# Attention heads taken in pairs, with value products on 64 columns each, in a two-layer diffusion backbone

## The chip, the cores and the metric

The kernel runs on one core of a Trainium2 chip. The metric is device time in microseconds (us) of one execution. Engines are named as in the profile: PE is TensorE, PEld its weight loads, DVE VectorE, ACT ScalarE, POOL GpSimd, SP SyncE, which issues most transfers.

## The reference, cut to what matters

512 latent tokens (a grid of 8 rows by 64 columns) and 256 context tokens, width 1024, go through two layers. Each layer is a mixer and a grouped-expert network. Layer 0 joins a bidirectional state-space scan with a neighbourhood attention (NA); layer 1 is a grouped-query attention (GQA). Everything is fp32. Both attentions have 16 heads of 64.

```python
# layer 0, NA, per grid row of 64 queries
s_lat = q_row @ k_blk.T * scale + bias      # window of all 8 rows x 16 columns, relative-position bias
s_lat = where(col_ok, s_lat, -inf)
s_ctx = q_row @ k_ctx.T * scale             # all 256 context keys
p = softmax(concat([s_lat, s_ctx]))
o = p[:, :nk] @ v_blk + p[:, nk:] @ v_ctx
# layer 0, context queries attend to the 256 context keys only
# layer 1, GQA: 16 query heads, 4 key/value heads, 512 queries, 768 keys
s = q @ k_all.T * scale
o = softmax(s) @ v_all
```

## The kernel before, in words

The kernel is a sequence of stages. In a stage every engine has its own instruction stream, written out by hand, and the streams are tied by semaphores; the next stage starts when all engines have left the one before. Weighted products ("product stages", `product_stage`) load fp32 weights into a ring of raw slots, ACT rounds each to a high part (L494), DVE takes the low part (L504), and PE makes three products of the parts (L1672).

Both attentions work in units: one head times 128 queries. Per unit PE makes the scores, DVE their maximum, ACT the exponent with its sum, DVE the scaling by the reciprocal, PE turns the probabilities by products with an identity, and ACT copies the turned ones out of PSUM. When all units of a head are copied, PE makes the value products, and their result is split into a high and a low part. A head's 64 channels lie in SBUF partitions 0 to 63 for an even head and 64 to 127 for an odd one, so a score product uses 64 rows of PE's array. An fp32 product shows as two records, each with its own weight load.

NA (`na_attention_stage`, from L1079) has 6 units a head, 4 latent and 2 context, 96 in all, in head order. A latent unit has two score products of 256 columns: 256 window keys (L1174) and 256 context keys (L1175); a context unit has the second only. Scores have four PSUM banks. PE runs: scores of unit i, value products of a head that is ready, then the turn of unit i-3 (L1183). DVE does the maximum of a latent unit in two passes, the context part (L1264) and the window part with the masked bias (L1267), and then the scaling (L1277) of the unit before. ACT does the exponent (L1223), the copy of unit i-3 (L1234) and the high part of the output (L1239); DVE the low part (L1281). The value products (L1194 context queries, L1198 context keys of latent queries, L1203 windows of 128 queries) take as weights the 128 columns of a pair of heads, of which the half that belongs to the head is used. POOL adds mask and bias for three column offsets per head (L1163) into two buffers. SP loads the bias of head h in 8 transfers (L1138) into one buffer; in its queue stand, in this order: the mask, the bias of head 0, 32 window loads of the values (L1147), one prefetched weight piece of the next stage (L392), and then the bias of heads 1 to 15, each when POOL is done with the one before.

GQA (`attention_stage`, from L1295) has 4 units a head, 64 in all, in head order. Scores are one product of 512 columns (L1330) and one of 256 (L1331) into two of four PSUM banks. PE runs: scores of unit n, value products of a ready head (6 key tiles of 512 columns in one go, L1349), the turn of unit n-2 (6 transposes, L1339). DVE: maximum (L1391), scaling (L1397) of the unit before, outputs (L1405, L1406). ACT: exponent (L1369) and copy (L1379) of unit n-2. The values are stored twice side by side, so that either half of the array's columns can be used. The output projection after it is a product stage with 2 raw slots, loaded during the attention, and 4 pairs of split slots.

Of the kernel before, what the change touches and what calls it, by code (L numbers as in the profile page):

```python
# [1078 lines left out]
def na_attention_stage(k, n, oT, prefetch):  # L1079

    nc = k.nc
# [7 lines left out]
    bias_in, bias_ok, mask_in, set_ok = k.sem("na_bias_in"), k.sem("na_bias_masked"), k.sem("na_mask_in"), k.sem("na_constants")  # L1091
# [7 lines left out]
    def is_lat(i):  # L1099
        return i % U < LT  # L1100
# [27 lines left out]
    with k.stage() as block:  # L1128

        @block.sync  # L1130
        def _(sp):
            def load_bias(h):
                if h >= 1:
                    sp.wait_ge(bias_ok, 3 * h)
                base = k.rpb_flat[0:1, 64 + h * 15 * 31 - QC:]
                for a in range(ROWS):
                    src = bass.AP(base.tensor, base.offset + 31 * a, [[1, QC], [31, ROWS], [1, WIDE]])
                    sp.dma_start(n["bias"][a * QC:(a + 1) * QC, :, :], src).then_inc(bias_in, 16)  # L1138
# [10 lines left out]
            for h in range(1, HEADS):  # L1149
                load_bias(h)  # L1150

        @block.gpsimd
        def _(pool):
# [3 lines left out]
            for h in range(HEADS):  # L1157
                pool.wait_ge(bias_in, 16 * ROWS * (h + 1))
                if h >= 2:
                    pool.wait_ge(mx_done, (h - 2) * U + LT)  # L1160
                for m, at in enumerate((BIAS_AT[0], BIAS_AT[1], BIAS_AT[3])):
                    mask = n["mask"][:, m * KC:(m + 1) * KC].unsqueeze(1).to_broadcast([P, ROWS, KC])
                    pool.tensor_tensor(n["masked"][:, h % 2, m, :, :], n["bias"][:, :, at:at + KC], mask, ALU.add)\  # L1163
                        .then_inc(bias_ok, 1)

        @block.tensor
        def _(pe):
            def scores(i):
                h, u = divmod(i, U)
                if i >= 4:  # L1170
                    pe.wait_ge(exp_done, i - 3)
                q = qT[rows_of(h), h // 2, u * P:(u + 1) * P]
                if is_lat(i):
                    pe.matmul(score_ps(i)[:, 0:HALF], q, window(h, u), start=True, stop=True)  # L1174
                pe.matmul(score_ps(i)[:, HALF:] if is_lat(i) else score_ps(i), q, kT[rows_of(h), h // 2, N_LAT:TOK],  # L1175
                          start=True, stop=True).then_inc(s_done, 1)
# [9 lines left out]
            def values(g):  # L1186
                h, is_ctx, last = groups[g]
                pe.wait_ge(pt_ok, last + 1)
                if g >= 2:
                    pe.wait_ge(o_ok, g - 1)  # L1190
                out = k.ps[:, 6 + g % 2, :]
# [1181 lines left out]
```

## Time and profile before

| | us |
|---|---|
| median of 3 runs | 3402.49 |
| lowest, highest | 3400.57, 3405.11 |
| the profiled execution | 3406.24 |
| span of its trace | 3404.5 |
| PE busy in the span | 2821.2 (83%) |
| DVE, ACT, POOL busy | 1875.3, 1546.4, 674.1 |

The span runs from the first to the last recorded instruction. Busy time of PE includes a product's latency, so a busy PE can still be far from its peak. The granted clock is given as a share of 2.4 GHz; it is 0.5 or 1.0 at any moment, and a value between is a mean over a stretch. Idle time is followed by what ended it.

### The profile page before, as it was taken

Reading aid. Unit: us, or ns where it says so; the run is one execution under the profiler, and the core shown is the slowest. Engines: PE = TensorE matmul, PEld = TensorE weight load, DVE = VectorE, ACT = ScalarE, POOL = GpSimd, SP = SyncE. Lnnn points to the kernel's source line nnn. Section 1 sums busy time; section 2 is a strip of 40 time slices with the busy share of each in tenths; the row PEclk is TensorE's granted clock in tenths of the full one; section 3 lists DMA queues with packets and bytes.
Section 4 is the critical chain, followed back from the end, with each engine's and each line's share of the span. In section 5 each row is a group of like instructions: output and inputs, shape, how many; then the busy total and the mean of one; then the engine's idle time right before and its main releaser. Section 6 shows DMA issues by size and latency. Waiting matters only on the chain. (4 is left out here: it accounts for less than half of the span.)

```text
span 3404.5 us, 31874 instructions
## 1 busy us (share of the span) xinstructions
PE 2821.2 (83%) x12326; PEld 2112.6 (62%) x12334; DVE 1875.3 (55%) x2116; ACT 1546.4 (45%) x1729; POOL 674.1 (20%) x300
## 2 busy tenths in 40 slices
PE   6969898759997988549999998277998459999993
PEld 2359575547884556438888886264445448888882
DVE  6841735433214554418777775635554358777773
ACT  5530331221113443108777775313443147777772
POOL 0000002010001110024545553000000035554441
PEclk9978856879997799759999999596998679999996
DMA  8930000112214111309999995400001349999992
GB/s 304 335 105 2 6 0 1 50 56 68 87 31 73 10 12 56 154 23 362 379 367 371 372 374 191 167 26 13 0 1 44 146 170 378 365 367 370 362 361 98
DMA packets 170678, 566.52 MB, mean 166 GB/s; under 512 B 52739, under 2 KB 67691, under 8 KB 121323
## 3 DMA queue, kind: packets, MB, share of 16 engines
q1 hardware_dynamic: 151455, 543.43, 43.6%
q0 software_dynamic: 19072, 21.05, 1.8%
q8 instruction: 99, 1.62, 0.2%
q14 instruction: 52, 0.43, 0.0%
HBM read 567.01 MB, written 43.53 MB: 179 GB/s over the span
## 5 line engine op out<-in xcount | busy, mean ns | idle before, releaser
L1833 ACT ACTIVATE expert_parts<-expert_raw 128x2048 fp32r<-128x2048 f32 x384 | 732.8, 1921 | 235.0 <-PE ps L1672 149.4
L1732 DVE TENSOR_TENSOR expert_parts<-expert_raw,expert_parts 128x2048 fp32r<-128x2048 f32 x320 | 731.4, 2321 | 98.4 <-ACT expert_parts L1833 98.4
L1672 PE MATMUL ps<-expert_parts,expert_rows_T 128*128 128x512 f32 x3072 | 746.7, 398 | 4.7 <-DVE expert_rows_T L1890 4.7
L1672 PEld LDWEIGHTS ps<-expert_parts,expert_rows_T 128*128 128x128 f32 x3072 | 574.8, 189 | 140.5 <-DVE expert_rows_T L1890 5.5
L1672 PE MATMUL ps<-expert_parts,expert_hidden_T 128*128 128x512 f32 x1536 | 366.0, 394 | 7.5 <-issue 7.5
L1672 PEld LDWEIGHTS ps<-expert_parts,expert_hidden_T 128*128 128x128 f32 x1536 | 292.2, 190 | 71.0 <-issue 7.9
L1732 POOL TENSOR_TENSOR expert_parts<-expert_raw,expert_parts 128x2048 fp32r<-128x2048 f32 x64 | 302.2, 4722 | 22.2 <-ACT expert_parts L1833 20.5
L363 PE MATMUL ps<-const,work 128*128 128x128 f32 x224 | 52.9, 416 | 197.3 <-DVE work L345 101.2
L1694 POOL DMA_INDIRECT pairs<-expert_rows,misc x64 | 98.2, 1534 | 550.0 <-ACT expert_rows L1853 550.0
L1688 POOL DMA_INDIRECT expert_rows<-rows,misc x64 | 179.9, 2811 | 44.0 <-PE ps L1776 32.7
L363 PEld LDWEIGHTS ps<-const,work 128*128 128x128 f32 x224 | 42.6, 218 | 207.9 <-DVE work L345 106.1
L1672 PE MATMUL ps<-mod_parts,cond_parts 128*2 128x512 f32 x576 | 137.2, 402 | 17.5 <-DVE mod_parts L504 17.5
L1391 DVE TENSOR_REDUCE misc<-ps 128x1 f32<-128x768 f32 x64 | 61.2, 956 | 133.1 <-PE ps L1331 132.9
L504 DVE TENSOR_TENSOR mod_parts<-mod_raw,mod_parts 128x2048 fp32r<-128x2048 f32 x48 | 109.8, 2291 | 28.2 <-DMA results<-in_b_mod_dram 14.4
L1672 PE MATMUL ps<-x_high,naqkv_parts 128*128 128x256 f32 (+1 forms) x512 | 124.1, 334 | 0.0
L1894 DVE TENSOR_TENSOR expert_hidden_T<-ps,expert_hidden_T 128x512 fp32r<-128x512 f32 x64 | 44.2, 691 | 145.0 <-ACT expert_hidden_T L1841 145.0
L1776 PE MATMUL ps<-const,expert_rows 128*128 128x128 f32 x512 | 68.2, 277 | 64.7 <-DMA expert_rows<-rows,misc 64.7
L494 ACT ACTIVATE mod_parts<-mod_raw 128x2048 fp32r<-128x2048 f32 x48 | 92.0, 1917 | 55.7 <-PE ps L1672 48.0
L1503 POOL MEMSET work<- 128x384 int32 x2 | 0.8, 417 | 584.4 <-issue 413.3
L1672 PEld LDWEIGHTS ps<-mod_parts,cond_parts 128*2 128x2 f32 x576 | 48.5, 84 | 105.6 <-issue 73.2
L1890 DVE TENSOR_TENSOR expert_rows_T<-ps,expert_rows_T 128x1024 fp32r<-128x1024 f32 x64 | 78.3, 1224 | 59.4 <-ACT expert_rows_T L1837 59.3
L1672 PE MATMUL ps<-xbc_x_high,xbc_parts 128*128 128x512 f32 (+1 forms) x384 | 95.2, 340 | 6.0 <-DVE xbc_parts L504 6.0
(327 smaller groups left out, 4682.2 us busy)
## 6 DMA issues: line engine op xcount, KB each, us to landing
expert_raw<-in_moe_w_gate_dram SPq DMA_DIRECT2D x128, 1024.0 KB, 6.5
expert_raw<-in_moe_w_up_dram SPq DMA_DIRECT2D x128, 1024.0 KB, 7.3
expert_raw<-in_moe_w_down_dram SPq DMA_DIRECT2D x128, 1024.0 KB, 7.9
mod_raw<-in_w_mod_dram SPq DMA_DIRECT2D x48, 1024.0 KB, 6.2
naqkv_raw<-in_ab_w_in_dram SPq DMA_DIRECT2D x24, 512.0 KB, 3.6
work<-pairs SPq DMA_DIRECT2D x20, 512.0 KB, 9.5
work<-mods SPq DMA_DIRECT2D x16, 512.0 KB, 7.4
xbc_raw<-in_ab_w_in_dram SPq DMA_DIRECT2D x12, 512.0 KB, 5.2
```

Source lines behind the costliest of these rows:

```text
L363: tr = pe.transpose(k.ps[:, 2 * (i % 2) + kk // 4, (kk % 4) * P:(kk % 4 + 1) * P], xn[:, i % 2, kk * P:(kk + 1) * P], k.ident)
L494: act.activation(slot(high_ring, c), slot(raw_ring, c), ACT.Copy).then_inc(hi_ok, 1)
L504: dve.tensor_tensor(slot(low_ring, c), slot(raw_ring, c), slot(high_ring, c).bitcast(F32), ALU.subtract).then_inc(lo_ok, 1)
L1391: dve.tensor_reduce(s[:, 1:2], scores_ps(n), AX.X, ALU.max, negate=True).then_inc(mx_done, 1)
L1672: mm = pe.matmul(out, stat[a], move[b], start=(first and i == 0), stop=(last and i == 2))
L1688: return pool.indirect_dma_start(out=dst, out_offset=None, in_=k.rows, in_offset=bass.IndirectOffsetOnAxis(ap=idx[:, 0:1], axis=0), bounds ...
L1694: return pool.indirect_dma_start(out=k.pairs, out_offset=bass.IndirectOffsetOnAxis(ap=idx[:, 1:2], axis=0), in_=src, in_offset=None, bound ...
L1732: return eng.tensor_tensor(r["low"][i % SPLIT], r["raw"][i % RAW], r["high"][i % SPLIT].bitcast(F32), ALU.subtract)
L1776: tr = pe.transpose(k.ps[:, 4 + kk // 4, (kk % 4) * P:(kk % 4 + 1) * P], r["xbs"][e % 2][:, kk * P:(kk + 1) * P], k.ident)
L1833: act.activation(r["high"][i % SPLIT], r["raw"][i % RAW], ACT.Copy).then_inc(hi_ok, 1)
L1890: dve.tensor_tensor(r["xT"][e % 2][1], x_ps, r["xT"][e % 2][0].bitcast(F32), ALU.subtract).then_inc(xT_ok, 1)
L1894: dve.tensor_tensor(r["hT"][1], h_ps, r["hT"][0].bitcast(F32), ALU.subtract).then_inc(hT_ok, 1)
```

## The change

The units of both attentions are taken in pairs: the same 128 queries of two neighbouring heads. In NA the order of units becomes (head 0, u), (head 1, u), (head 0, u+1) and so on; PE makes the scores of both, then turns two units. The value products of the two heads alternate, and each takes only its own 64 columns of weights and writes its own 64 PSUM partitions. Biases of two heads have a buffer each, and both first ones are loaded ahead of the value windows; POOL's sums wait per mask block. In GQA the values of a pair are spread over the four steps of the next pair: after the first turn of a step two products, after the second one. The turned probabilities have buffers for two pairs, the maximum of both units comes before both scalings, and the output projection gets 6 raw slots, loaded during the attention.

NA:

```diff
-    for h in range(HEADS):
-        groups += [(h, False, h * U + LT - 1), (h, True, h * U + U - 1)]
+    for h in range(0, HEADS, 2):
+        groups += [(h + a, False, h * U + 2 * LT - 2 + a) for a in range(2)]
+        groups += [(h + a, True, h * U + 2 * U - 2 + a) for a in range(2)]
+    def unit(i):
+        return i // (2 * U) * 2 + i % 2, i % (2 * U) // 2
...
@@ sync
             def load_bias(h):
-                if h >= 1:
-                    sp.wait_ge(bias_ok, 3 * h)
+                if h >= 2:
+                    sp.wait_ge(bias_ok, 6 * (h // 2 - 1) + 5 + h % 2)
...
             load_bias(0)
+            load_bias(1)
             sp.wait_ge(n["v_stored"], 16)
...
             prefetch(sp)
-            for h in range(1, HEADS):
+            for h in range(2, HEADS):
                 load_bias(h)
@@ gpsimd
-            for h in range(HEADS):
-                pool.wait_ge(bias_in, 16 * ROWS * (h + 1))
-                if h >= 2:
-                    pool.wait_ge(mx_done, (h - 2) * U + LT)
+            last_block = (0, 2, 3)
+            for h in range(0, HEADS, 2):
                 for m, at in enumerate((BIAS_AT[0], BIAS_AT[1], BIAS_AT[3])):
...
+                    for a in range(2):
+                        if m == 0:
+                            pool.wait_ge(bias_in[a], 16 * ROWS * (h // 2 + 1))
+                        if h >= 2:
+                            pool.wait_ge(mx_done, (h - 2) * U + 2 * last_block[m] + a + 1)
...
@@ tensor
             def scores(i):
-                h, u = divmod(i, U)
+                pair_of = (i, i + 1)
                 if i >= 4:
-                    pe.wait_ge(exp_done, i - 3)
+                    pe.wait_ge(exp_done, i - 2)
...
                 if is_lat(i):
+                    for j, qq in zip(pair_of, q):
+                        h, u = unit(j)
+                        pe.matmul(score_ps(j)[:, 0:HALF], qq, window(h, u), start=True, stop=True)
+                for j, qq in zip(pair_of, q):
+                    h, u = unit(j)
+                    pe.matmul(score_ps(j)[:, HALF:] if is_lat(j) else score_ps(j), qq, kT[rows_of(h), h // 2, N_LAT:TOK],
+                              start=True, stop=True).then_inc(s_done, 1)
...
             def values(g):
+                heads = [(groups[g + a][0], k.ps[a * HD:(a + 1) * HD, 6 + a, :]) for a in range(2)]
...
+                def own(v, h):
+                    return v[:, h * HD:(h + 1) * HD]
...
                         for j in range(2):
-                            mm = pe.matmul(out[:, u * P:(u + 1) * P], pair(n["v_window"][u][j], h),
-                                           pt[:, h % 2, j, u * P:(u + 1) * P], start=False, stop=(u == LT - 1 and j == 1))
+                            for h, out in heads:
+                                mm = pe.matmul(out[:, u * P:(u + 1) * P], own(n["v_window"][u][j], h),
+                                               pt[:, h % 2, j, u * P:(u + 1) * P], start=False,
+                                               stop=(u == LT - 1 and j == 1))
...
-            for i in range(N + LAG + 2):
+            for i in range(0, N + LAG + 5, 2):
                 if i < N:
                     scores(i)
-                while g < len(groups) and groups[g][2] <= i - LAG - 1:
+                while g < len(groups) and groups[g + 1][2] <= i - LAG - 1:
                     values(g)
-                    g += 1
-                if LAG <= i < N + LAG:
-                    turn(i - LAG)
+                    g += 2
+                for j in (i - LAG, i - LAG + 1):
+                    if 0 <= j < N:
+                        turn(j)
@@ vector, maximum
-                if u == 0:
-                    dve.wait_ge(bias_ok, 3 * (h + 1))
+                if is_lat(i) and u != 2:
+                    dve.wait_ge(bias_ok, 6 * (h // 2) + 2 * MASK_OF[u] + h % 2 + 1)
```

GQA, the new stage where it differs:

```diff
+            def scores(i):
+                if i >= 2:
+                    pe.wait_ge(exp_done, i)
+                for a, b in ((0, N_LAT), (N_LAT, TOK)):
+                    for j in (i, i + 1):
+                        h, u = unit(j)
+                        mm = pe.matmul(score_ps(j)[:, a:b], g["qT"][rows_of(h), h // 2, u * P:(u + 1) * P],
+                                       g["kT"][rows_of(h), h // 4, a:b], start=True, stop=True)
+                        if a:
+                            mm.then_inc(s_done, 1)
...
+            def values(h, kt):
+                if kt == 0:
+                    pe.wait_ge(pt_ok, h // 2 * 2 * U + 2 * U - 1 + h % 2)
+                    if h >= 2:
+                        pe.wait_ge(o_ok, h - 1)
+                mm = pe.matmul(k.ps[rows_of(h), 6 + h % 2, :], g["vd"][:, kt, h // 4, rows_of(h)], pt_of(h)[:, kt, :],
+                               start=(kt == 0), stop=(kt == NT - 1))
...
+            products = [(h + a, kt) for h in range(0, HEADS, 2) for kt in range(NT) for a in range(2)]
+            for m in range(N // 2 + U + 1):
+                if m < N // 2:
+                    scores(2 * m)
+                for a in range(2):
+                    if 1 <= m <= N // 2:
+                        turn(2 * m - 2 + a)
+                    if m > U:
+                        first = 3 * (m - U - 1) + 2 * a
+                        for h, kt in products[first:first + 2 - a]:
+                            values(h, kt)
@@ scalar
+            for i in range(N + 2):
+                if i < N:
+                    exponent(i)
+                if i >= 2:
+                    copy_turned(i - 2)
@@ vector
+            for m in range(N // 2 + U + 2):
+                done = m - 2 * U - 1
+                if done >= 0 and done % U == 0:
+                    for a in range(2):
+                        take(done // U * 2 + a)
+                if m < N // 2:
+                    for a in range(2):
+                        maximum(2 * m + a)
+                    for a in range(2):
+                        normalise(2 * m + a)
@@ layer_even, layer_odd
-    n["bias"] = k.rw[:, 20992:20992 + ROWS * WIDE].rearrange("p (r c) -> p r c", r=ROWS)
+    n["bias"] = k.overlay("na_bias", R3 + 7 * TOK, 2 * ROWS * WIDE).rearrange("p (s r c) -> p s r c", s=2, r=ROWS)
...
-                            rings(k, "gqaout", k.misc_at + 2560, 2, W, 4), k.xt_r)
+                            rings(k, "gqaout", k.results_at + NT * D, 6, W, 4), k.xt_r)
```

## Rows read from the trace of the kernel before

**Rows 1.** The page: PE's busy share and granted clock in 40 equal slices, in tenths.

```profile
PE   6969898759997988549999998277998459999993
...
PEclk9978856879997799759999999596998679999996
```

**Rows 2.** Busy time by stretch: us, PE, PEld, DVE, ACT, POOL, PEclk, DMA share, GB/s.

```profile
1020.50:1322.00 301.50, 252.36 (x1024) 160.53 (x1024) 156.28 (x576) 128.75 (x323) 36.01 (x50) 0.82 0.19 27
2333.00:2606.00 273.00, 248.48 (x832) 128.31 (x832) 126.77 (x224) 111.97 (x195) 0.00 (x0) 0.93 0.01 4
```

**Rows 3.** Timeline at NA's start: start us, us, engine, line, instruction, idle before.

```profile
1021.18 3.74 SPq L1138 DMA_DIRECT2D work<-rpb_flat  x8
...
1027.15 2.09 POOL L1163 TENSOR_TENSOR work<-work 128x256 f32<-128x256 f32 x3 [5.73 <-DMA work<-rpb_flat]
...
1049.22 2.09 POOL L1163 TENSOR_TENSOR work<-work 128x256 f32<-128x256 f32 x3 [19.98 <-DMA work<-rpb_flat]
...
1051.34 0.48 DVE L1264 CUSTOM_DVE_ANT_0 misc<-ps,misc 128x256 f32<-128x256 f32 x1 [13.60 <-POOL work L1163]
```

**Rows 4.** Timeline of PE in NA, a cold unit and a value burst.

```profile
1162.10 1.11 PE L1183 MATMUL ps<-const,negb 128*128 128x128 f32 x4
1163.14 1.22 PE L1174 MATMUL ps<-work 64*128 64x256 f32 x2
...
1165.14 3.31 PE L1198 MATMUL ps<-xt,work 128*128 128x512 f32 x4
1168.29 1.05 PE L1203 MATMUL ps<-xt,work 128*128 128x128 f32 x8
1169.18 0.61 PE L1203 MATMUL ps<-xt 128*128 128x128 f32 x4
```

**Rows 5.** The same view, one unit at full clock.

```profile
1177.85 0.70 PE L1174 MATMUL ps<-work 64*128 64x256 f32 x2
...
1179.50 0.70 PE L1174 MATMUL ps<-work 64*128 64x256 f32 x2
```

**Rows 6.** NA's wide value products: duration ns min/median/max, first and last start.

```profile
L1198 PE MATMUL ps<-xt,work x64: 592/824/1222, 1053.9 to 1315.9; 128*128 128x512 f32 x64
```

**Rows 7.** GQA, 2390 to 2570 us, by line: count, busy us, mean ns, idle before.

```profile
L1391 DVE TENSOR_REDUCE misc<-ps 128x1 f32<-128x768 f32 x46 | 43.9, 955 | 85.2 <-PE ps L1331 85.0
L1369 ACT ACTIVATE misc<-ps,misc 128x768 f32<-128x768 f32 x46 | 41.5, 901 | 54.7 <-DVE misc L1391 54.7
...
L1379 ACT ACTIVATE xt<-ps 128x768 f32<-128x768 f32 x45 | 36.1, 803 | 44.2 <-PE ps L1339 44.2
...
L1369 ACT ACTIVATION_READ_ACCUMULATOR misc<-ps,misc 128x1 f32 x46 | 8.9, 193 | 0.0
```

**Rows 8.** Timeline of PE in GQA: the last cold scores and the first value burst.

```profile
2356.21 2.07 PE L1330 MATMUL ps<-work 64*128 64x512 f32 x2
...
2359.06 7.11 PE L1349 MATMUL ps<-xt,work 128*128 128x512 f32 x12
```

**Rows 9.** Stretches of GQA, and one microsecond amid transposes, columns as in rows 2.

```profile
2333.00:2359.00 26.00, 25.19 (x52) 13.00 (x52) 9.19 (x16) 10.53 (x18) 0.00 (x0) 0.50 0.11 41
2363.00:2588.00 225.00, 207.08 (x746) 107.52 (x744) 110.93 (x196) 97.07 (x169) 0.00 (x0) 1.00 0.00 1
2362.00:2363.00 1.00, 1.00 (x2) 0.31 (x2) 0.00 (x0) 0.00 (x0) 0.00 (x0) 0.74 0.00 0
2182.00:2183.00 1.00, 0.00 (x0) 0.00 (x0) 1.00 (x1) 0.95 (x1) 0.00 (x0) 1.00 0.00 0
```

**Rows 10.** Timeline at the start of GQA's output projection.

```profile
2610.57 1.22 PE L1672 MATMUL ps<-gqaout_parts,gqa_o_high 128*128 128x512 f32 x2 [6.40 <-DVE gqaout_parts L504]
```

**Rows 11.** Timeline of PE where only transposes run.

```profile
2177.61 1.97 PE L363 MATMUL ps<-const,work 128*128 128x128 f32 x8 [61.55 <-DVE work L345]
2180.07 1.82 PE L363 MATMUL ps<-const,work 128*128 128x128 f32 x8 [0.49 <-DVE work L345]
```

More of the change, by code:

```diff
@@ L1196, in values @@
                 else:
                     for j in range(CT):
-                        pe.matmul(out, pair(n["v_ctx"][:, j, :], h), pt[:, h % 2, 2 + j, :], start=(j == 0), stop=False)
+                        for h, out in heads:
+                            pe.matmul(out, own(n["v_ctx"][:, j, :], h), pt[:, h % 2, 2 + j, :], start=(j == 0), stop=False)
                     for u in range(LT):
-                        if h == 0:
+                        if g == 0:
                             pe.wait_ge(v_in[u], 16 * 8)
@@ L1338, in turn @@
+            def turn(i):
+                pe.wait_ge(p_ok, i + 1)
+                if i >= 1:
+                    pe.wait_ge(pt_ok, i)
                 for kt in range(NT):
                     tr = pe.transpose(k.ps[:, 4 + kt // 4, (kt % 4) * P:(kt % 4 + 1) * P],
-                                      prob_of(n)[:, kt * P:(kt + 1) * P], k.ident)
+                                      prob[:, i % 4, kt * P:(kt + 1) * P], k.ident)
                 tr.then_inc(turned, 1)
-            def values(i):
-                h, last = groups[i]
-                pe.wait_ge(pt_ok, last + 1)
-                if i >= 2:
-                    pe.wait_ge(o_ok, i - 1)
-                for kt in range(NT):
-                    mm = pe.matmul(k.ps[:, 6 + i % 2, :], vv(h, kt), pt[:, h % 2, kt, :],
-                                   start=(kt == 0), stop=(kt == NT - 1))
-                mm.then_inc(pv_done, 1)
@@ L1353, in _ @@
-            i = 0
-            for n in range(N + 4):
-                if n < N:
-                    scores(n)
-                while i < len(groups) and groups[i][1] <= n - 3:
-                    values(i)
-                    i += 1
-                if 2 <= n < N + 2:
-                    turn(n - 2)
+            def values(h, kt):
[5 more added lines that the diff above has]
+                               start=(kt == 0), stop=(kt == NT - 1))
+                if kt == NT - 1:
+                    mm.then_inc(pv_done, 1)
@@ L1399, in take, with maximum, normalise @@
[L1399 to L1404 removed]
+            def maximum(i):
+                dve.wait_ge(s_done, i + 1)
+                dve.tensor_reduce(st[:, i % 4, 1:2], score_ps(i), AX.X, ALU.max, negate=True).then_inc(mx_done, 1)
+            def normalise(i):
+                s = st[:, i % 4, :]
+                dve.wait_ge(exp_done, i + 1)
+                link(dve.reciprocal(s[:, 3:4], s[:, 2:3]))
+                dve.tensor_scalar(prob[:, i % 4, :], prob[:, i % 4, :], s[:, 3:4], None, ALU.mult).then_inc(p_ok, 1)
@@ L1405, in take @@
+            def take(h):
+                dve.wait_ge(pv_done, h + 1)
+                hi, lo = [x[rows_of(h), h // 2, 0:N_LAT] for x in oT]
+                src = k.ps[rows_of(h), 6 + h % 2, :]
                 link(dve.tensor_copy(hi, src))
                 dve.tensor_tensor(lo, src, hi.bitcast(F32), ALU.subtract).then_inc(o_ok, 1)
-            i = 0
-            for n in range(N + 5):
-                if n < N:
-                    maximum(n)
-                if 1 <= n <= N:
-                    normalise(n - 1)
-                while i < len(groups) and groups[i][1] <= n - 4:
-                    take(i)
-                    i += 1
+            for m in range(N // 2 + U + 2):
[8 more added lines that the diff above has]
+                        normalise(2 * m + a)
```

133 lines of the change are left out of this document (53 added, 80 removed).

## The prediction, made before the changed kernel was run

> **What bounds the kernel now.** I read the page's forty slices first: TensorE (PE) is busy nearly everywhere, and the two attentions are slices 13 to 16 and 28 to 31, where its granted clock is not full throughout [rows 1]. The view by stretches puts the neighbourhood attention (NA) at 301.5 us, PE busy 252 of them at a mean clock of 0.82, VectorE (DVE) 156 and ScalarE (ACT) 129; the grouped-query attention (GQA) is 273 us, PE 248 at 0.93, DVE 127, ACT 112 [rows 2]. So PE is what ends most waits, and two things set it: how its records follow each other, and which of two clocks it has. A third cost stands at NA's start in the timeline: the first eight bias loads let the mask sums begin at 1027, the next head's bias lies behind 32 value-window loads on the SP queue, so POOL starts its sums at 1049.2, and DVE sits idle for 13.6 us until 1051.3 [rows 3].
>
> A unit is one head times 128 queries. Every fp32 product is two records on PE, and the second holds the first one's rows, so they run one after the other. In NA at 1.2 GHz (clock 0.5) a turn of four transposes takes 1.04 us from its start to the scores' start, and the four score records 2.00: 3.04 us a latent unit. The value burst begins with four 512-column records in 3.15 us, the clock rising inside it, and 128-column records afterwards follow each other by 0.11 us [rows 4]. At 2.4 GHz scores plus turn take 1.65 us a unit [rows 5]. The bare streams are 0.107 us for 128 columns, 0.213 for 256 and 0.427 for 512 at full clock (the first is 8 records in the 0.89 us from 1168.29 to 1169.18; the others are in proportion), double when cold [rows 4]. What is over, 0.36 warm and 0.5 cold, is the change from one shape of array to another and back, per unit. NA's period is (1315.9 - 1053.9)/15 = 17.5 us a head by the first and last record of 16 bursts, 35 a pair [rows 6]. DVE needs 156.3/8 = 19.5 a pair, ACT 16 [rows 2].
>
> **NA, part by part.** (a) Two heads' scores lie in different rows of the array (0-63, 64-127) and are now adjacent. No row of before has two such products next to each other, so I bound it: no overlap, 8 records of 0.213 warm (1.71 us for two latent units), as now; or complete overlap, 4 records (0.85). I take the middle that follows from records starting in order: A1; A2 with B1; B2 with A3; A4 with B3; B4: 5 slots, 1.07 us. A context pair takes 3 instead of 4. (b) Turns are unchanged in number. The shape changes twice for two units instead of four times. (c) Values: both heads of a pair now alternate, each on its 64 columns. The moving columns are the same, so a lone product costs what it did; overlap in the same order makes 4 records of 512 columns per head into 5 slots for two heads and 16 window records per head into 17 for two: 2.13 + 1.8 warm, 4.3 + 3.6 cold, against 7.0 and 13.6. The context values: 5 slots of 0.213, 1.07 against 1.7.
> Sum for a pair, cold: 4 latent steps of (2.13 + 1.71 + 0.5) = 17.4, 2 context steps of (1.28 + 0.85 + 0.5) = 5.3, values 8.4 and 2.6 with a change of shape each: 33.7 us. Warm: 9.1 + 2.9 + 4.6 + 1.4 = 18.0, which is under DVE's 19.5; with about 3 us in which DVE starves behind the burst I take 22.5. For the clock I take 0.8 as now, 60% of the time warm: 1/(0.4/33.7 + 0.6/22.5) = 26, rounded up to 26.5 for waits on copies.
> (d) Bias: load_bias(1) is moved ahead of the window loads. That is 8 more issues, 3.7 us of the SP queue by the row of the first eight [rows 3], ahead of the 32 window loads and the prefetch of one weight piece. First values are wanted only some 30 us later, so the windows' delay is covered. Unit 1 now needs the second head's bias: about 3 us of wait behind it on DVE, ACT and PE. The 13.6 us stall goes. The loads of heads 2 and 3 stand behind windows and prefetch, land about 1053 (the present next head's sums began at 1049.2 with 4 us less of issues ahead [rows 3]), and are needed about 1057: little cover, 0 to 5 us at risk. POOL waits per mask block, each freed early; its 48 sums (36 us of 301) stay hidden [rows 2].
> So: first maximum at 1028, 12 units cold at 2.3 (4.35 a step of two, and waits) plus 3 us of wait, burst over at about 1067; 7 pairs x 26.5 = 186; 6 us of tail: end at 1259 against 1321. **NA: -62 us.**
>
> **GQA, part by part.** Units are 7.83 us for two now (46 in 180 us), with the exponent 0.90, its accumulator about 0.19, the copy 0.80 and the maximum 0.96 [rows 7]. After: scores in the order A512, B512, A256, B256: 3 slots of 0.427 and 2 of 0.213 = 1.7 us instead of 2.56. Values lose their burst: a step of two units carries two products after one turn and one after the other: 3 + 2 slots of 0.427 = 2.13 instead of 2.56. That makes five changes of shape a step. The score banks are not doubled, and the new order is a loop: scores 1.9 with the last record's end, first maximum 0.96, exponent and accumulator 1.08, copy 0.80, second turn 0.65, one value product 0.85, changes of shape and semaphores 0.5: 6.75 us. Behind the second turn's wait for that copy stand the value product and the next scores; ACT reaches the copy only after the exponent. PE's own work is 5.1 + 1.0, hidden in the loop. DVE takes two outputs before a maximum every fourth step, which delays it by about 1 us: 7.0 us a step. Cold, PE's work leads: 3.4 + 2.56 + 4.27 + 1.3 = 11.5, with the takes 11.7.
> The stage starts cold. Before, scores and turns were dense for 26 us at 0.50 and only the first burst of full products, from 2359.06, brought the clock up at about 2362.5; it then stayed at 1.00 for 225 us [rows 8, 9]. After, values begin only at the sixth step: 5 cold steps of 8.0 (scores 3.4, 0.96, 1.08, 0.80, turn 1.28, changes 0.5) = 40 us, 1.5 more cold with values = 17, then 25.5 x 7.0 = 178, and 12 for the last turns, four value-only steps and takes: 247 against 273. **GQA: -26 us.**
> The output projection's 6 raw slots instead of 2 move four 512 KB loads into the attention, which moves next to nothing otherwise [rows 2]. Before, PE waited there 6.4 us for the first split pieces, which had been loaded [rows 10]; the later ones came in time. I cost it at nothing; the cover is PE's first two pieces, and without it a few us either way.
> Sum: -88 us. The profiled execution took 3406.2 around a span of 3404.5, 0.1% over the median of 3402.5; from the median I get **3314 us**.
>
> **A rule about the clock.** A run of two batches of eight fp32 transposes and nothing else, from 2177.6, brought the clock to 1.00 by 2182 [rows 9, 11], so I let the turns count toward it. The Trainium skill (TensorE: Matmul & The Clock Gate, "Part 4: PE-mode transpose") says that transposes do not count as PE activity in the same way; the trace speaks against it here. By that rule the GQA rival below would be likelier.
>
> **Rivals.** *No overlap* (the half columns then bring nothing, since a product costs its moving columns): GQA steps 7.85 warm and 14.1 cold, 284 us, +11; NA keeps the stall's end and the saved changes of shape, 31 a pair, -34. Result 3380. For: nothing of before shows two tiles at once. Chance 0.20.
> *Overlap from the first record*, B1 beside A1: warm GQA steps of 5.9, -22 us more, NA some -8 more: 3284. Against: records in these rows never start before the one ahead has streamed. Chance 0.08. The Trainium skill states that for products in different row groups (same page, "Part 3: Packing small matmuls": starts some 4 ns apart); no row of before shows it.
> *Warm throughout*: once up, the clock holds through either stage; NA 22.5 a pair, -90, GQA 230, -43: 3269. For: GQA held 1.00 for 225 us on half-row scores; against: NA's mean is 0.82 [rows 2]. Chance 0.12.
> *Slower: GQA stays at 1.2 GHz.* Its values are the only thing that raised the clock, and they are now cut into pieces of one and two products, with turns and scores between. Then 40 + 27 x 11.7 + 16 = 372, +99, and with NA at -62 the sum is +37: 3439. Each cold step costs 4.7, so it decides from about 20 cold steps of the 27. For: 26 us of dense cold work before any value [rows 8, 9]. Against: transposes alone raised the clock at 2182 [rows 9, 11], and both kinds now stand in every step. Chance 0.15.
>
> **How the numbers follow.** The forecast holds 0.45; it is the likeliest, so 3314. Its own range, over stalls and the share of cold time, is 3285 to 3345. To hold 8 in 10 the range reaches to both faster rivals and to no overlap: 3262 to 3390. The measurement can tell about 0.2% (7 us) from nothing. Slower is the last rival, 0.15; within 0.2% a no-overlap case that loses its rest, 0.03; faster 0.82.
>
> **What would show it.** The gaps from one head's score record to its partner's: 0 in a third slot if I am right, 0.21 or 0.43 us if not. DVE's wait on POOL near 1051 gone, about 3 us near 1030 instead. GQA steps near 7.0 us with ACT's copy as what ends the second turn's wait. The clock of GQA 0.50 until about 2385, then 1.00. A GQA clock of 0.5 behind that point, or PE busy time that has not fallen by a fifth in the two stages, would make the prediction wrong.

## The result, and the profile after

The changed kernel takes **3277.7 us** (median of 4 runs, 3274.9 to 3278.8) against 3403.8 for the kernel before beside it (4 runs, 3400.6 to 3409.5): a ratio of 0.9626, 95% interval 0.961 to 0.9643. That is 126 us less; the forecast was 88 us less. The profiled execution has a span of 3276.4.

The page of the changed kernel, busy share and granted clock of TensorE in 40 slices:

```profile
PE   6959899668997778539999998194887379999993
...
PEclk9979855889999889559999999595999589999996
```

Slices 13 to 15 (NA) and 28 to 30 (GQA) now hold a PE that is idle part of the time. The view by stretches, columns as in [rows 2]:

```profile
1020.70:1244.50 223.80, 155.21 (x1024) 97.25 (x1024) 164.66 (x576) 126.23 (x322) 35.49 (x50) 0.85 0.25 36
2259.00:2480.00 221.00, 175.22 (x832) 82.01 (x832) 129.92 (x224) 109.78 (x193) 0.00 (x0) 0.94 0.04 15
```

NA lasts 223.8 us instead of 301.5 (-78, forecast -62), GQA 221 instead of 273 (-52, forecast -26). The counts of PE's records are those of [rows 2], 1024 and 832, and their busy time fell by 97 and 73 us: the same products, side by side. VectorE's work did not shrink, in NA it grew by 8.4 us, so it is now NA's busiest engine.

One warm step of GQA, all engines, in time order (start, us, engine, line, idle before):

```profile
2383.31 1.56 PE L1368 MATMUL ps<-work 64*128 64x512 f32 x8
2384.80 0.87 PE L1378 MATMUL ps<-const,misc 128*128 128x128 f32 x6
2384.90 1.82 DVE L1434 TENSOR_REDUCE misc<-ps 128x1 f32<-128x768 f32 x2 [1.78 <-PE ps L1368]
2385.60 1.08 PE L1387 MATMUL ps<-results,work 128*64 128x512 f32 x4
2385.89 0.90 ACT L1411 ACTIVATE misc<-ps,misc 128x768 f32<-128x768 f32 x1 [2.67 <-DVE misc L1434]
2386.69 0.19 ACT L1411 ACTIVATION_READ_ACCUMULATOR misc<-ps,misc 128x1 f32 x1
2386.78 0.80 ACT L1420 ACTIVATE xt<-ps 128x768 f32<-128x768 f32 x1
...
2387.73 0.85 PE L1378 MATMUL ps<-const,misc 128*128 128x128 f32 x6 [1.05 <-DVE misc L1440]
...
2388.51 1.07 PE L1387 MATMUL ps<-results,work 128*64 128x512 f32 x2
...
2389.51 1.13 PE L1368 MATMUL ps<-work 64*128 64x512 f32 x4
```

From one step's scores to the next it is 6.20 us. The eight score records take 1.49 us to the turn's start. The same view over only 2383.25 to 2383.35 lists the records that have started by then:

```profile
2383.31 0.70 PE L1368 MATMUL ps<-work 64*128 64x512 f32 x2
```

Two records start together at 2383.31, and the next two at 2383.84: head B's first record stands beside head A's first, not beside its second. The Trainium skill (TensorE: Matmul & The Clock Gate, "Part 3: Packing small matmuls") says that products in different row groups start some 4 ns apart; the trace agrees. PE then stands 1.05 us ahead of the second turn. The profile puts this down to L1440, but that turn needs the scaled unit of the step before, long done; what ends just ahead of it, at 2387.58, is ScalarE's copy.

The granted clock (seventh column) at GQA's start:

```profile
2263.00:2269.00 6.00, 4.01 (x14) 2.32 (x14) 3.51 (x8) 1.93 (x5) 0.00 (x0) 0.50 1.01 372
2269.00:2275.00 6.00, 4.61 (x20) 2.62 (x19) 2.67 (x6) 3.33 (x6) 0.00 (x0) 0.59 0.02 7
2275.00:2281.00 6.00, 3.94 (x17) 2.38 (x16) 3.06 (x6) 3.39 (x6) 0.00 (x0) 0.72 0.00 0
...
2293.00:2299.00 6.00, 4.95 (x25) 2.26 (x24) 2.92 (x6) 3.24 (x7) 0.00 (x0) 0.88 0.00 0
```

It leaves 0.50 (1.2 GHz) in the third step, some 15 us into the stage and over 20 us ahead of the first value product (2295.76), although PE is busy for only 4.6 us of 6. It does not stay up at once: from 2274.0 to 2294.4 it changes between the two levels, with a mean of 0.75, and from 2294.5 to 2480 it is 1.00. Before, it stayed at 0.50 for 26 us with PE busy for 25 [rows 9].

NA's start shows the same: 0.50 for some 10 us, then 1.00 ahead of the first value burst (1048.71).

```profile
1028.00:1038.30 10.30, 3.97 (x16) 2.62 (x16) 7.11 (x29) 3.61 (x9) 3.65 (x5) 0.51 0.90 200
1038.40:1058.80 20.40, 13.30 (x105) 8.31 (x104) 13.21 (x54) 11.90 (x32) 4.09 (x6) 1.00 0.72 156
```

PE in NA's first value burst, then VectorE's three waits for POOL:

```profile
1048.71 1.94 PE L1226 MATMUL ps<-xt,work 128*64 128x512 f32 x8
1050.48 1.04 PE L1232 MATMUL ps<-xt,work 128*64 128x128 f32 x16
1051.35 0.61 PE L1232 MATMUL ps<-xt 128*64 128x128 f32 x8
1051.79 0.61 PE L1232 MATMUL ps<-xt,misc 128*64 128x128 f32 x8
1052.33 0.66 PE L1202 MATMUL ps<-const,misc 128*128 128x128 f32 x4
```

```profile
1028.05 0.48 DVE L1296 CUSTOM_DVE_ANT_0 misc<-ps,misc 128x256 f32<-128x256 f32 x1 [8.38 <-POOL work L1175]
...
1031.98 0.48 DVE L1296 CUSTOM_DVE_ANT_0 misc<-ps,misc 128x256 f32<-128x256 f32 x1 [2.71 <-POOL work L1175]
...
1054.40 0.48 DVE L1296 CUSTOM_DVE_ANT_0 misc<-ps,misc 128x256 f32<-128x256 f32 x1 [6.02 <-POOL work L1175]
```

The burst for two heads takes 3.6 us, four slots for eight wide records. It is over at 1052.3, where the forecast had 1067. The 13.6 us stall of [rows 3] is gone; 2.7 us stand at unit 1 instead, and 6.0 us at the second pair, whose bias comes late.

POOL's mask sum and VectorE's scalings of a unit (L1309) around 1116:

```profile
1116.51 0.73 POOL L1175 TENSOR_TENSOR work<-na_bias,work 128x256 f32<-128x256 f32 x1 [5.75 <-DVE misc L1301]
```

```profile
1114.83 0.49 DVE L1309 TENSOR_SCALAR misc<-misc 128x512 f32<-128x512 f32 x1
1116.54 0.98 DVE L1309 TENSOR_SCALAR negb<-negb,misc 128x512 f32<-128x512 f32 x1
```

A scaling takes 0.49 us, and 0.98 where a sum runs beside it. The sums are six single ones a pair now, and those of the last five pairs each hit a scaling; before, three ran back to back per head and slowed one. Over NA, 27 of the 64 scalings of latent units take 0.98 to 1.05 us now and 5 of those of context units 0.92 instead of 0.35, where before it was 13 and none. That makes some 10 us, which covers VectorE's extra 8.4.

### The profile page after: what moved, and what is told of

Same layout as the page of the kernel before. It is cut to its first block and busy times, and to the rows that moved or that the text cites. A ratio compares the mean times of both kernels' runs of the same rounds, so it can differ in the third digit from the quotient of the medians.

```text
span 3276.4 us, 31857 instructions
## 1 busy us (share of the span) xinstructions
PE 2650.7 (81%) x12326; PEld 2002.7 (61%) x12334; DVE 1886.8 (58%) x2116; ACT 1542.7 (47%) x1729; POOL 673.1 (21%) x300
## 5 line engine op out<-in xcount | busy, mean ns | idle before, releaser
L1774 POOL TENSOR_TENSOR expert_parts<-expert_raw,expert_parts 128x2048 fp32r<-128x2048 f32 x64 | 302.4, 4725 | 22.3 <-ACT expert_parts L1875 20.6
L1411 ACT ACTIVATE misc<-ps,misc 128x768 f32<-128x768 f32 x64 | 57.7, 902 | 92.5 <-DVE misc L1434 92.5
```

The costliest lines, as they stand in the source:

```text
L1411: act.activation(prob[:, i % 4, :], score_ps(i), ACT.Exp, bias=s[:, 1:2], accum_out=s[:, 2:3])\
L1774: return eng.tensor_tensor(r["low"][i % SPLIT], r["raw"][i % RAW], r["high"][i % SPLIT].bitcast(F32), ALU.subtract)
```

## The experiments

All ran beside the kernel before, whose medians there were 3406.7 to 3409.2, 0.1 to 0.2% over the 3403.8 above. "Under" and "over" compare medians with the changed kernel's 3277.7, so some 5 us aren't told apart. A time given for a take is when VectorE starts on the low part of a finished output.

### Full columns

```diff
-heads = [(groups[g + a][0], k.ps[a * HD:(a + 1) * HD, 6 + a, :]) for a in range(2)]
+heads = [(groups[g + a][0], k.ps[:, 6 + a, :]) for a in range(2)]
...
-return v[:, h * HD:(h + 1) * HD]
+return v[:, (h // 2) * P:(h // 2 + 1) * P]
```

(and the same in GQA's values.) 

> The changed kernel, but each value product of both attentions takes the 128 columns of its pair of heads again and writes all 128 partitions. Theory (two products on different halves of the columns run side by side): NA's value records follow each other singly again, 3.5 us more per pair for the latent and 0.8 for the context queries at full clock, 8 pairs: +34. In GQA two products after the first turn cost 1.7 us instead of 0.9, inside an idle time of 1.05 us, and one change of shape less: 0 to +0.3 a step. Together 3300 to 3315 us. Rival (the half columns bring nothing, the gain is from paired scores and order): 3278 within 3.

Measured: 3304.9 us, ratio 0.9698 [0.9682, 0.9715]. In NA the burst is serial again:

```profile
1139.13 3.80 PE L1226 MATMUL ps<-xt,work 128*128 128x512 f32 x8
1142.77 1.95 PE L1232 MATMUL ps<-xt,work 128*128 128x128 f32 x16
```

3.64 us for eight wide records instead of 1.77. NA's last output is taken at 1270.1 instead of 1243.9, GQA's first and last take lie 162.6 us apart instead of 160.3: there the four-record values take 1.88 instead of 1.08 and fill the idle time ahead of the second turn, a warm step is even shorter (6.06 us instead of 6.20), and the loss comes at the end, where only values run. So each head's own columns are worth about 27 us, nearly all of it in NA.

### The heads in turn, not alternated

```diff
-for j in range(CT):
-    for h, out in heads:
+for h, out in heads:
+    for j in range(CT):
```

(in every product of both stages.) 

> The changed kernel, but within a pair all products of the first head stand before all of the second: scores A window, A context, B window, B context; values all of A, then all of B, own columns kept. Theory 1 (PE looks a little past a record that waits for its tile, so neighbours must alternate): scores keep part of the overlap, value bursts lose nearly all, NA +30, GQA's clock rises later, 3300 to 3320. Theory 2 (it looks far ahead): 3278 within 3. Theory 3 (records start strictly in order): as theory 1, and the scores lose more than half of the overlap: three slots of 0.213 instead of two plus the second head's last, 1.3 us for a latent pair, 3315 to 3335.

Measured: 3294.2 us, 0.9666 [0.9649, 0.9683]. PE in one burst:

```profile
1137.13 0.60 PE L1229 MATMUL ps<-xt 128*64 128x128 f32 x4
1137.57 0.27 PE L1229 MATMUL ps<-xt,misc 128*64 128x128 f32 x1
1137.58 0.64 PE L1224 MATMUL ps<-xt,work 128*64 128x512 f32 x1
1137.68 0.49 PE L1229 MATMUL ps<-xt,misc 128*64 128x128 f32 x3
1138.06 1.45 PE L1224 MATMUL ps<-xt,work 128*64 128x512 f32 x3
```

The second head's first wide record starts at 1137.58, beside the last four of the first head's 20 records: the burst takes 6.7 us instead of 3.6. The scores, with four records of head A ahead of B's first, overlap in full (two start together at 2390.12, eight take 1.50). So in both places PE took the partner from four records on, and not from further (nothing between 4 and 20 was tried). None of the three expectations held as a whole: the bursts lose as theory 1 said, the scores nothing as theory 2 said, and the time, 17 us over, lies between their ranges. The same page and section of the Trainium skill says that matmuls start strictly in program order; here B's first record starts with A's first and ahead of A's later ones, and the measurement decides.

### The bias move alone, on the kernel before

```diff
-if h >= 1:
-    sp.wait_ge(bias_ok, 3 * h)
+if h >= 2:
+    sp.wait_ge(bias_ok, 3 * (h - 1))
...
 load_bias(0)
+load_bias(1)
...
-for h in range(1, HEADS):
+for h in range(2, HEADS):
```

(with two bias buffers, indexed by h % 2; heads and products as before.) 

> The kernel before with one part of the change: two bias buffers and the bias of heads 0 and 1 loaded ahead of the value windows. Theory: the stall of 13.6 us on DVE at NA's second head goes, nothing is put in its place, since head 1's bias is wanted only after six units: 3390 to 3394. Rival (the windows now land later and the first value products wait for them instead): 3400 to 3404.

Measured: 3403.3 us (10 runs, 3396.3 to 3408.9), 0.9984 [0.9974, 0.9994]. Against the 3407.8 of the kernel before beside it that is some 5 us less, where the theory had 8 to 12 and the rival next to nothing. The wait of 13.6 is not in the trace any more, but NA's last take is at 1325.8 against 1320.8, and PE over the stretch of [rows 2] is slower:

```profile
1020.50:1321.50 301.00, 265.74 (x1013) 167.32 (x1012) 156.59 (x574) 128.12 (x318) 36.49 (x50) 0.79 0.19 27
```

PE is busy for 265.7 us at a mean clock of 0.79, where before it was 252.4 at 0.82. In this execution the stall was paid back in time at 1.2 GHz. It is the slowest of the ten (3408.9), so it shows how the gain can be lost and not where the 5 us of the median come from. Why the clock took that course isn't settled; the theory that a stall's end shortens a stage by the stall fell.

### Two raw slots

```diff
-k.results_at + NT * D, 6, W, 4)
+k.results_at + NT * D, 2, W, 4)
```

> The changed kernel with 2 raw slots in GQA's output projection instead of 6. Theory: the four earlier loads bring nothing, because PE has two split pieces to work on while the next ones land: 3278 within 2. Rival: 3 to 6 us slower, since ACT waits for the third piece.

Measured: 3278.7 us, 0.9619 [0.9603, 0.9635]. The six slots bring nothing.

### POOL's sums in one block

```diff
-pool.wait_ge(mx_done, (h - 2) * U + 2 * last_block[m] + a + 1)
+pool.wait_ge(mx_done, (h - 2) * U + 2 * last_block[2] + 2)
```

> In NA, POOL now waits for the previous pair's last latent maxima and then runs its six mask sums of a pair in one block, beside the context units, in place of six single sums spread over the pair. Theory (a VectorE scaling takes 0.98 to 1.05 us in place of 0.49 when a POOL sum runs beside it, and six a pair do so): only two or three scalings a pair are then slowed, VectorE's busy time in NA falls by 5 to 8 us, and as VectorE paces the warm pairs, the time falls by 3 to 8 us, to 3270 to 3275. Rival 1 (the slowing costs nothing, since ACT and PE cover it): busy time falls, time stays within 2 us of the changed kernel's. Rival 2 (the sums now come too late for the next pair's first unit): VectorE waits for POOL at each pair's start, 0.7 to 2 us each, and the time rises by 5 to 15 us.

Measured: **3259.1 us**, 0.9569 [0.9553, 0.9585], 19 us under the changed kernel, more than twice what the theory gave. From the second take of NA to the last, the changed kernel and this one:

```profile
1058.70:1243.90 185.20, 135.84 (x888) 84.70 (x888) 143.91 (x494) 109.36 (x282) 27.00 (x37) 0.84 0.15 14
```

```profile
1056.10:1224.80 168.70, 125.72 (x888) 78.69 (x888) 132.60 (x494) 109.03 (x282) 28.75 (x37) 0.91 0.16 15
```

VectorE is busy 11.3 us less, over the 5 to 8 expected, and the clock is at 0.91 instead of 0.84, so that PE needs 10 us less as well: 16.5 us together. (This execution was 2.4 us ahead before the edit could act. With two raw slots, where NA is the changed kernel's, the first and last take lie 190.3 us apart instead of 187.7, so such a stretch varies by some 3 us by itself; here they lie 171.2 apart.)

### ScalarE's first copy ahead of the exponents

```diff
-for i in range(N + 2):
-    if i < N:
-        exponent(i)
+for i in range(0, N + 2, 2):
     if i >= 2:
         copy_turned(i - 2)
+    if i < N:
+        exponent(i)
+        exponent(i + 1)
+    if i >= 2:
+        copy_turned(i - 1)
```

> GQA only: ScalarE's order in a step becomes copy of the first turned unit, exponent, exponent, copy of the second, in place of exponent, copy, exponent, copy. Theory (the step of 6.20 us is the loop scores 1.49, maximum 0.96, exponent 1.09, copy 0.80, second turn 0.77, value product 1.0; ahead of both exponents, the copy leaves this loop): the steady step falls to about 5.5 us, where VectorE's and ScalarE's own work (about 4.8 and 4.0 us) begin to count, 25 steps give 15 to 20 us, the time is 3258 to 3264. Rival 1 (TensorE's work bounds the step): step stays at 6.1 to 6.2, time within 2 us of the changed kernel's. Rival 2 (the first exponent is now held back behind the copy): step 6.5 or more, time over 3285.

Measured: **3246.9 us**, 0.9536 [0.952, 0.9552], 31 us under. PE in one step:

```profile
2341.69 1.56 PE L1368 MATMUL ps<-work 64*128 64x512 f32 x8
2343.18 0.87 PE L1378 MATMUL ps<-const,misc 128*128 128x128 f32 x6
2343.98 1.08 PE L1387 MATMUL ps<-xt,work 128*64 128x512 f32 x4
2345.04 0.84 PE L1378 MATMUL ps<-const,misc 128*128 128x128 f32 x6
2345.82 1.07 PE L1387 MATMUL ps<-xt,work 128*64 128x512 f32 x2
2346.82 1.56 PE L1368 MATMUL ps<-work 64*128 64x512 f32 x8
```

A step of 5.13 us in which PE has no gap: the copy was in the loop, and without it PE's own work sets the step, but for every fourth one, which has the takes and is 6.41 us long. The theory had 5.5 us a step and 15 to 20 us in all. The clock is at 1.00 from 2273.8 on, some 20 us sooner than in the changed kernel, which the theory did not have.

### NA's outputs taken two units later

```diff
-while g < len(groups) and groups[g][2] <= i - LAG - 2:
+while g < len(groups) and groups[g][2] <= i - LAG - 4:
```

(ScalarE; on VectorE 3 becomes 5.) 

> NA only: ScalarE and VectorE take a pair's outputs two units later in their orders. Theory (ScalarE stands 4.2 us in its take of the first head's output until the value burst is over, 7 times, and VectorE and TensorE wait behind its exponent): these waits fall under 1 us and NA is 8 to 16 us shorter, time 3262 to 3270. Rival (the wait only moves: the next pair's copies wait for the burst as well, or VectorE's own work sets the period): NA's period stays within 0.5 us of 26.9 a pair and the time within 3 us of the changed kernel's.

Measured: 3284.4 us (3277.3 to 3284.7), 0.9634 [0.9618, 0.965]: no gain. The rival had the mechanism, though the median is 7 us over and not within 3. VectorE's waits for the take fell from 17.8 to 7.1 us, but ScalarE's copies now wait for turns behind the burst (14.2 us between 1060 and 1240) and PE's context values for those copies (19.6 us). The wait behind each burst moved and did not go.

### The scores of a pair apart

```diff
+if j > i:
+    pe.wait_ge(s_done, i + 1)
```

(in both stages, with the first head's products ahead of the second's.)

> In both attentions TensorE waits for the first head's scores before it issues the second head's, so the scores of a pair do not overlap; the value products stay as in the changed kernel. Theory (paired values and the order of the steps bring most of it; the warm GQA step is a loop in which the first head's maximum starts 1.28 us after the scores' start, as against 1.49 now): GQA's warm step stays at 6.2 to 6.5 us although TensorE's scores take 2.7 in place of 1.49; cold steps and NA's pairs, where TensorE leads, are longer by 0.2 to 0.4 us a unit while the clock is down; the time is 3285 to 3300. Rival 1 (the overlap of the scores is what shortened the GQA step): step 7.2 to 7.5 us, GQA +28 us, time over 3310. Rival 2 (nothing): within 3 us of 3278.

Measured: 3354.7 us, 0.9856 [0.9838, 0.9874], **77 us over** the changed kernel; every case in the expectation was too low. NA's last take is at 1286.1, 42 us later, and GQA is 28 us longer. PE and then the clock at GQA's start, which is 2302 here:

```profile
2345.27 1.54 PE L1380 MATMUL ps<-const,misc 128*128 128x128 f32 x6
2347.80 1.51 PE L1380 MATMUL ps<-const,misc 128*128 128x128 f32 x6 [0.99 <-ACT xt L1422]
2349.24 5.91 PE L1370 MATMUL ps<-work 64*128 64x512 f32 x8
2355.08 1.54 PE L1380 MATMUL ps<-const,misc 128*128 128x128 f32 x6
2356.56 1.57 PE L1389 MATMUL ps<-xt,work 128*64 128x512 f32 x4
2358.06 0.87 PE L1380 MATMUL ps<-const,misc 128*128 128x128 f32 x6
```

```profile
2348.00:2354.00 6.00, 5.94 (x12) 2.91 (x12) 1.74 (x3) 2.15 (x5) 0.00 (x0) 0.50 0.00 0
2354.00:2360.00 6.00, 6.00 (x22) 2.74 (x21) 2.43 (x5) 2.69 (x6) 0.00 (x0) 0.70 0.00 0
```

The clock stays at 0.50 for 55 us with PE busy for 49 of them, and rises only when value products begin; a cold step takes 9.8 us. NA's start is alike, with PE busy 27.5 of 32.5 us:

```profile
1028.00:1060.50 32.50, 27.50 (x72) 16.32 (x74) 17.57 (x68) 12.74 (x33) 7.88 (x11) 0.50 0.78 164
2302.00:2357.50 55.50, 49.08 (x106) 24.54 (x106) 19.55 (x34) 19.05 (x33) 0.00 (x0) 0.50 0.16 57
```

Once warm, a step of GQA takes 6.74 (2442.18 to 2448.92), not 6.2 to 6.5, as the second maximum waits for B's scores. Twenty warm steps without takes, 0.54 us longer each, are 11 of the 28 us; the first six steps are the other 17 (57.8 us instead of 40.5). By span the edit costs 70 us (3345.8, the fastest of its four, against 3276.4). Not all of it is the overlap: B's scores now also wait for A's end to be signalled, by the records' starts 0.26 us a step while cold and 0.22 once warm, which over the 32 steps of GQA and the 48 of NA is an estimated 20 us at most. That leaves 50 to 70 us for the overlap, and a large part of it comes by way of the clock: two small products at once brought it up, one after the other did not. The kernel before, whose scores have no such wait, stayed at 0.50 in the same way [rows 9].

### Both edits that paid

> The changed kernel with both edits that paid: POOL's mask sums of a pair in one block (alone 19 us under the changed kernel) and ScalarE's first copy of a GQA step ahead of both exponents (alone 31 us under it). Theory (they act in different stages, NA and GQA, and share nothing): the gains add, 3278 - 19 - 31 = 3228, range 3222 to 3236. Rival (part of the 19 us of the POOL edit is not its own but chance in the clock's course, as its first pair was already 2.4 us early before the edit can act): 3235 to 3246.

Measured: **3228.9 us** (3228.2 to 3229.2), 0.9467 [0.9446, 0.9488]. The gains add, as the theory had it; NA's first and last take lie 171.4 us apart, as with the block alone, so the block's gain repeats. This kernel beats both.

### The second head's bias late

```diff
 load_bias(0)
-load_bias(1)
...
-for h in range(2, HEADS):
+for h in range(1, HEADS):
```

> The changed kernel with the second head's bias loads moved back behind the 32 window loads, where the next head's were before. Theory (the new order of the pairs needs the second head's bias at its unit 1, so the move ahead is part of what makes the pairs possible, and the old 13.6 us stall comes back larger): VectorE waits about 20 us for POOL after its first latent maximum, until 1048 to 1050, NA is 18 to 24 us longer and the time is 3296 to 3303. Rival 1 (the stall is given back, as the first kernel with only its bias moved showed, 5 us for 13.6, because the clock's course changes): time 3280 to 3292. Rival 2 (the clock is lost at the start as well, cold pairs follow): over 3305.

Measured: 3295.5 us, 0.966 [0.9637, 0.9684], 18 us over. VectorE's timeline:

```profile
1047.59 0.48 DVE L1295 CUSTOM_DVE_ANT_0 misc<-ps,misc 128x256 f32<-128x256 f32 x1 [20.21 <-POOL work L1174]
```

A wait of 20.2 us, and NA's last take at 1262.1, 18.2 later. In the paired order the move is necessary, and this stall is not given back.

### Small mask sums

```diff
+rows = ROWS if h == 0 else 1
-pool.tensor_tensor(n["masked"][:, a, m, :, :], n["bias"][:, a, :, at:at + KC], mask, ALU.add)
+pool.tensor_tensor(n["masked"][:, a, m, 0:rows, :], n["bias"][:, a, 0:rows, at:at + KC], mask, ALU.add)
```
 

> The changed kernel with POOL's mask sums of heads 2 to 15 cut to one row of eight (the other rows keep the first pair's values, so the bias of these heads is left out); all waits and loads stay. Theory (a VectorE scaling beside a POOL sum takes 0.98 in place of 0.49, six a pair, 42 in the 7 pairs): scalings are all near 0.49 to 0.55, VectorE's busy time in NA is 17 to 20 us less (42 x 0.49), and the time falls by 15 to 22 us, to 3256 to 3263, at or under the kernel with the sums in one block. Rival 1 (the slowing is not from POOL's sums): scalings stay at 0.98, time within 3 us of 3278. Rival 2 (the gain of the block came from another cause, such as the waits on POOL): scalings are short but the time stays over 3270.

Measured: 3267.5 us, 0.9577 [0.9555, 0.9599], 10 us under, less than expected and less than the block's 19; it lies between the theory's time and rival 2's. From the second take of NA to the last:

```profile
1057.50:1233.40 175.90, 132.66 (x888) 82.50 (x888) 129.25 (x494) 108.67 (x282) 9.01 (x36) 0.86 0.16 14
```

From the second pair on every latent scaling takes 0.49 to 0.57 us. VectorE's busy time is 129.3 us, 15 less than in the changed kernel (17 to 20 were expected, with 42 slowed scalings where there are some 30) and 3 less than with the block, yet the block's NA is shorter: its clock is 0.91 instead of 0.86. So the collision is real and VectorE's time is only part of what it costs; the other part of the block's gain is the clock's course, and why it runs better there stays open.

### Bias ahead of the prefetch

```diff
+load_bias(2)
+load_bias(3)
 prefetch(sp)
```

(on the kernel with both edits.) 

> The kernel with both edits (sums in one block, copy ahead of the exponents; 3229 us), and the bias loads of heads 2 and 3 moved ahead of the prefetched weight piece. Theory (that piece of 512 KB and its issue stand ahead of these 16 loads, and VectorE waits 6.0 us for POOL until 1052 to 1054 at the second pair): the wait shrinks to 3 to 5 us and the time falls by 1 to 3 us, to 3226 to 3228. Rival (the window loads keep the queues full until 1050, so the bias lands when it did, or the clock's course takes the gain back): wait stays at 5.5 to 6.5 us and the time at 3228 to 3231.

Measured: 3229.7 us (5 runs), 0.9475 [0.9462, 0.9488], no change, as the rival had it, though the wait shrank as the theory had it. The wait fell from 5.86 to 4.17 us, with another 0.72 for the second head; NA's last take is at 1225.7 instead of 1226.2. What the wait gave stayed within what can be told apart.

## Why the prediction was right and where it failed

The sign, the range and both stages' directions held. The time was 36 us too high. The step that failed is the bound chosen for two adjacent products: **"records starting in order", 5 slots for a score pair, where the runs show 4**. I ruled against overlap from the first record because records of the same rows never start before the one ahead has streamed; that says nothing of records in other rows, as the timeline at 2383.31 and the heads in turn show. Scores of 1.49 us instead of 1.9 are 0.41 of the gap from 6.75 to 6.20; the rest is in the 0.5 allowed for changes of shape and semaphores. The takes' 1 us came as forecast (2318.26 to 2325.47 is 7.2). The 26 steps after the first six take 167 us instead of the forecast's 184. That ScalarE's copy ends the second turn's wait came as forecast as well.

**The clock in GQA** was mis-sized for the same reason. The forecast kept 1.2 GHz for some 50 us, until value products. That is what happens with the scores apart: 55 us at 0.50, then values. With the scores side by side it first rose after 15 us, and the first six steps take 40.5 us instead of 51.5. So the slower rival had in part a real mechanism: without the overlap the clock does stay down until values begin, but it then did rise, at the first values, cut into pieces as they are (2354 to 2360 above), which that rival denied. I had let the turns count on the strength of [rows 11]; nine turns of six transposes between single scores did not raise the clock in 55 us. The Trainium skill's sentence that transposes do not count in the same way (same page, "Part 4: PE-mode transpose") fares better in that run than in [rows 9, 11]; no run took the turns out of an attention, so what they count there stays open.

The rival of overlap from the first record was the true one. Its 3284 is 6 us off: its warm step of 5.9 was 6.20, made up for by the clock's early rise, which it did not have.

**NA.** The period of 26.5 us a pair measured about 26.8 by the wide values' first and last records (1048.7 to 1237.3 over seven pairs, the last burst's 1.3 taken off), but that it came so close is luck. With the clock of 0.84 that NA had, the forecast's own terms, 33.7 cold and 22.5 warm, give 25.2 us, and with the complete overlap less; waits and collisions of over 1.6 us a pair that it did not have made up for it. VectorE takes 20.6 a pair instead of 19.5, for the collisions with POOL, whose 48 sums I had costed as hidden. (The warm values are also 0.3 too high in that sum, 2.13 + 1.8 + 0.36 being 4.3; as VectorE's 19.5 was the bound, nothing hangs on it.) The 15 us by which NA ends sooner than forecast are the start: 12 cold units were costed, but the clock was up by about 1038 and the burst over at 1052.3 instead of 1067. This is the failed step again: with the scores apart the clock stays at 0.50 there until 1060. The bias terms held in kind: 2.7 us at unit 1 (3 forecast), 6.0 at the second pair (0 to 5), because the first pair was faster.

The half columns paid 27 us, in NA; in GQA their gain lay in idle time, as the loop in the forecast implied. The six slots brought nothing, as costed. The output projection's wait is 7.85 us instead of the 6.40 of [rows 10].

## What to carry to other kernels

When the trace of before has no row for two things side by side, price the complete overlap as a case of its own and follow it through to the clock: here 50 to 70 of 126 us hung on it. Alternate the partners closely: here a partner four records on was taken, and one twenty records on had to wait. After a change that unloads one engine, read the loop again for what is now in it: a copy's place in ScalarE's order was worth 31 us and the place of POOL's sums 19 in the changed kernel (neither was tried on the kernel before). And a stall's length is not its price where the clock moves: one of 13.6 us was worth some 5 in one order of work, while one of 20 cost 18 in another.

## What the runs showed of the hardware

- Two half-row products of two heads start together and take the time of one; the partner's first record starts beside the first head's though four records stood ahead of it, and in the value burst it started only beside the last four of twenty.
- PE's busy time in the trace did not foretell the granted clock. In GQA it rose from 0.50 after 15 us while paired scores and turns ran, 4.6 us of 6 busy, and stayed at 0.50 for 55 us while single scores and turns ran, 5.94 of 6 busy.
- A VectorE scaling from and to SBUF went from 0.49 to 0.98 us beside a POOL sum of 0.73. The Trainium skill (SBUF — State Buffer, "SBUF: two separate sides") says that GpSimd and some forms of VectorE's instructions hold a shared port pair as a lock, and that the one which starts later blocks fully. The kernels agree that they collide. How long is another matter: with 0.70 us of the sum left the scaling would take 1.19, an estimate by that rule if all of its own 0.49 came after the sum, and it took 0.98. In the kernel before, one that started at 1154.15, 0.04 us ahead of a sum, took 1.05, so the earlier start did not spare it.
- Six sums back to back slowed two scalings a pair, one of a latent and one of a context unit; six single ones slowed six.
